# Down projection of a decoder layer's MLP: seven block products in four chunks in place of eight

## The chip, the cores and the metric

The kernel runs on one core of one Trainium2 chip. The metric is the device time of one execution in microseconds (us). The core has a matrix engine (TensorE, PE in the profile; PEld are its weight loads), VectorE (DVE), ScalarE (ACT), GpSimd (POOL) and a queue engine that issues the transfers (SyncE, SP; SPq is its queue). Engines run their own instructions in order and wait for each other through semaphores.

## The reference, cut to what matters

One layer of a hybrid decoder: retention and latent attention branches, merged by gates, then a squared-ReLU MLP with a residual. There are 520 tokens to finish (512 of the prompt, 8 of running sequences); the model width is 1024 and the MLP's inner width 4096. Everything is float32. The change touches only the last of these lines:

```
h = h + (mixed @ lp['w_out']).astype(h.dtype)
u = jax.nn.relu(rms_norm(h, lp['norm_ffn']) @ lp['w_up'])
return h + ((u * u) @ lp['w_down']).astype(h.dtype)
```

The kernel takes the norm's factor out of the product: relu is homogeneous, so with g the norm's gain the MLP's part is relu((h*g) @ w_up) squared, times w_down, times 1/(mean of h squared + eps). The factor is per token and is applied at the end.

## The kernel before, in words

Tokens lie along the free dimension, features along the 128 partitions. To keep float32 accuracy every operand is split in two float32r parts, hi (a copy, rounded) and lo (the operand less hi), and every product is three: hi by hi, hi by lo, lo by hi. The lo part of the activations and the hi and lo parts of the weights are made on the fly.

All dense products of the end of the kernel run through one helper, `Chain`, over a list of `Linear` stages. A stage is a loop over pairs of weight tiles of 128 output features (1024 by 128 values, 512 KB). For each tile SP loads it into `ring.raw[s]` (`Chain.fetch`, two buffers), ScalarE copies it to `ring.hi[s]` (`Chain.hi`), VectorE subtracts to `ring.lo[s]` (`Chain.lo`), and TensorE runs 48 matmuls (8 blocks of the contracted dimension, three products, two token halves `b` of 260 columns) into `ps[s]`, all recorded at L1669. ScalarE, VectorE and GpSimd then take the result out.

`feed_forward` gives the chain four stages: up (16 tiles of inner features), down (8 output tiles, each from two weight tiles, `s` = 0 and 1, of 1024 inner features), up again for the other 2048 inner features, down again. After an up tile ScalarE makes the relu (`rl`, L2331) and its square as `u_hi` (L2333), VectorE squares once more (L2337) and subtracts to `u_lo` (L2340). After a down tile VectorE adds the PSUM to `m.acc` (`y_sum`, L2346 and L2349); in the second down stage it also multiplies with the norm's factor `m.rx` (L2354) and adds the residual `m.h` (`x_again`, L2356), and SP stores the tile (L2365, L2369). The norm's factor is made from one product with ones (L2314) and a reciprocal on VectorE (L2322) at the start of the first down stage.

The two stages ahead of this, `mix` and `out`, end with `m.h`; GpSimd sums its squares there (L2282, L2284).

## Time and profile before

| | |
|---|---|
| Time of the kernel, three runs | 1371.47, 1373.81 (median), 1375.22 us |
| Profiled execution: span from first to last instruction | 1370.9 us |
| Its own time beyond the span | none is listed apart from the span |
| Busy share over the span | PE 98%, DVE 55%, ACT 45%, POOL 20% |
| Mean granted TensorE clock | 0.998 of full speed |
| MLP, from its first to its last matmul | 999.2 to 1366.1 us |

Start times are us from the first instruction. Matmuls are pipelined: one shows a duration of about 0.28 us, but the next starts 0.12 us after it, so TensorE's pace is read from start to start or from the busy time of a stretch and its count. "128x260" is partitions by elements per partition. What stands in brackets behind a row of the timeline is the idle time of the engine ahead of it and who ended it.

### The profile page before, as it was taken

The page shows a single profiled execution, that of the slowest core. Times are in us where ns is not written, and L with a number is a line of the kernel's source. Part 1 is how long each engine was busy: PE and PEld are TensorE (multiplying, and loading weights), DVE is VectorE, ACT ScalarE, POOL GpSimd, SP SyncE. Part 2 cuts the span into 40 slices and gives each one's busy share as a digit, 9 for nine tenths or more (in the row PEclk, how much of TensorE's full clock was granted, in tenths as well). Part 3 has the DMA queues.
Part 4 walks back from the last instruction along what each step waited for, and adds up shares of the span by engine and source line. Part 5 has one row for each costly group of instructions (what it writes and reads, how often), then busy time and mean ns, then how long its engine had stood idle before and what let it go on. Part 6 is the DMA issues. An engine that isn't in the chain of part 4 may idle for free.

```text
span 1370.9 us, 31598 instructions
## 1 busy us (share of the span) xinstructions
PE 1348.6 (98%) x11139; PEld 1286.7 (94%) x11139; DVE 758.2 (55%) x1477; ACT 611.7 (45%) x1505; POOL 277.4 (20%) x469
## 2 busy tenths in 40 slices
PE   7999999999999999999999999999999999999998
PEld 7878888999998999999988889899999999999998
DVE  5775555456746657557465656555654533344443
ACT  5643343465655656556534555422233311233211
POOL 0510000355545545555400000000410000000000
PEclk9999999999999999999999999999999999999999
DMA  6033221565646556556454544333232222222232
GB/s 245 20 110 116 72 71 56 181 175 159 186 139 182 161 152 185 158 167 181 128 175 162 208 168 161 111 117 117 91 101 90 94 96 91 82 90 93 94 114 84
DMA packets 110333, 177.59 MB, mean 130 GB/s; under 512 B 13185, under 2 KB 84162, under 8 KB 108482
## 3 DMA queue, kind: packets, MB, share of 16 engines
q1 hardware_dynamic: 110210, 176.05, 40.4%
q8 instruction: 65, 1.06, 0.3%
q14 instruction: 58, 0.48, 0.1%
HBM read 163.98 MB, written 11.89 MB: 128 GB/s over the span
## 4 chain that ended last, share of the span: by engine, by line
PE 86%; issue 2%; SPq 1%; DVE 1%; ACT 0%; DMA 0%; POOL 0%; ACTq 0%; POOLq 0%; DVEq 0%
PE ps L1669 35%; PE ps L1382 25%; PE ps L1843 10%; PE ps L659 5%; PE ps L1408 2%; PE ps L725 1%; PE ps L745 1%; PE ps L1894 1%; PE ps L1883 1%; PE ps L1398 1%; SPq L1001 1%; PE ps L735 1%; PE ps L1897 1%; SPq L997 1%; PE ps L1390 0%
## 5 line engine op out<-in xcount | busy, mean ns | idle before, releaser
L1382 PE MATMUL ps<-wq_hi,ct_hi 128*128 128x260 f32 x1024 | 301.4, 294 | 1.4 <-POOL ct_lo L1064 1.4
L1382 PE MATMUL ps<-wq_hi,ct_lo 128*128 128x260 f32 x1024 | 289.5, 283 | 0.0
L1382 PE MATMUL ps<-wq_lo,ct_hi 128*128 128x260 f32 x1024 | 289.3, 283 | 0.0
L1229 DVE TENSOR_REDUCE k_sums<-k_squares 128x8 f32<-128x512 f32 (+1 forms) x256 | 175.2, 684 | 174.2 <-ACT k_squares L1127 171.7
L1064 POOL TENSOR_TENSOR ct_lo<-ct_raw,ct_hi 128x256 fp32r<-128x256 f32 x256 | 188.9, 738 | 357.5 <-ACT ct_hi L1120 197.4
L1127 ACT ACTIVATE k_squares<-ps 128x512 f32<-128x512 f32 x256 | 153.2, 598 | 169.6 <-PE ps L1382 165.5
L1382 PEld LDWEIGHTS ps<-wq_hi,ct_hi 128*128 128x128 f32 x1024 | 193.2, 189 | 4.9 <-issue 3.8
L1382 PEld LDWEIGHTS ps<-wq_lo,ct_hi 128*128 128x128 f32 x1024 | 193.2, 189 | 0.0
L1382 PEld LDWEIGHTS ps<-wq_hi,ct_lo 128*128 128x128 f32 x1024 | 192.6, 188 | 0.0
L1564 ACT ACTIVATE ring_hi<-ring_raw 128x1024 fp32r<-128x1024 f32 x88 | 89.1, 1013 | 164.7 <-PE ps L1669 122.3
L1569 DVE TENSOR_TENSOR ring_lo<-ring_raw,ring_hi 128x1024 fp32r<-128x1024 f32 x88 | 110.4, 1254 | 25.0 <-ACT ring_hi L1564 23.6
L1843 PE MATMUL ps<-x_hi,ring_hi 128*128 128x260 f32 x384 | 113.2, 295 | 1.4 <-DVE gates L2070 1.4
L1843 PE MATMUL ps<-x_lo,ring_hi 128*128 128x260 f32 x384 | 108.5, 283 | 0.0
L1843 PE MATMUL ps<-x_hi,ring_lo 128*128 128x260 f32 x384 | 108.4, 282 | 0.0
L1120 ACT ACTIVATE ct_hi<-ct_raw 128x256 fp32r<-128x256 f32 x256 | 107.1, 419 | 2.0 <-DMA ct_raw<-in_ct 2.0
L1669 PE MATMUL ps<-u_lo,ring_hi 128*128 128x260 f32 x512 | 103.1, 283 | 0.0
L1669 PE MATMUL ps<-x_lo,ring_hi 128*128 128x260 f32 x512 | 103.1, 283 | 0.0
L1669 PE MATMUL ps<-x_hi,ring_lo 128*128 128x260 f32 x512 | 102.6, 282 | 0.0
L1669 PE MATMUL ps<-u_hi,ring_lo 128*128 128x260 f32 x512 | 102.6, 282 | 0.0
L1669 PE MATMUL ps<-u_hi,ring_hi 128*128 128x260 f32 x512 | 102.5, 281 | 0.0
L1669 PE MATMUL ps<-x_hi,ring_hi 128*128 128x260 f32 x512 | 102.3, 281 | 0.0
L1843 PEld LDWEIGHTS ps<-x_hi,ring_hi 128*128 128x128 f32 x384 | 72.3, 188 | 8.1 <-issue 7.4
(329 smaller groups left out, 2906.3 us busy)
## 6 DMA issues: line engine op xcount, KB each, us to landing
ct_raw<-in_ct SPq DMA_DIRECT2D x256, 144.0 KB, 2.4
c_values<-in_c SPq DMA_DIRECT2D x256, 128.0 KB, 2.4
ring_raw<-in_wmain SPq DMA_DIRECT2D x40, 512.0 KB, 3.8
ring_raw<-in_up SPq DMA_DIRECT2D x32, 512.0 KB, 3.2
ring_raw<-in_down SPq DMA_DIRECT2D x32, 512.0 KB, 3.4
z_scratch<-z_staged SPq DMA_DIRECT2D x16, 268.0 KB, 4.2
z<-z_scratch SPq DMA_DIRECT2D x4, 1072.0 KB, 7.0
state_new<-in_state SPq DMA_DIRECT2D x4, 1024.0 KB, 4.9
```

The costliest lines, as they stand in the source:

```text
L659: mm = nc.tensor.matmul(self.ps[3][:, b, 0:HT], w[:, k, :], x[:, k, b * HT:(b + 1) * HT], start=(k == 0 and j == 0), stop=(k == KD - 1 and ...
L725: nc.tensor.matmul(to[:, a:e], q, k[0:QK, a:e], start=True, stop=False)
L1064: nc.gpsimd.tensor_tensor(ctl[:, j, :], ct[:, half, j, 0:KVL], cth[:, j, :].bitcast(F32), ALU.subtract).then_inc(ct_lo, 1)
L1120: nc.scalar.activation(cth[:, j, :], ct[:, half, j, 0:KVL], ACT.Copy).then_inc(ct_hi, 1)
L1127: nc.scalar.activation(k2[:, j].rearrange("p b h d -> p b (h d)"), d[:, :, 0:4 * ND], ACT.Square).then_inc(sq_done, 1)
L1229: dve.tensor_reduce(to, k2[:, j].rearrange("p b h d -> p (b h) d"), AX.X, ALU.add).then_inc(red_done, 1)
L1382: mm = nc.tensor.matmul(k_ps[j % 2][:, f, 0:WQN], ch[:, j, r * P:(r + 1) * P], of_sequence(w, b)[:, r, f, :], start=(r == 0 and x == 0), s ...
L1408: nc.tensor.matmul(acc_ps[32 * j:32 * j + 32, 0:KVL + 1], pall[:, GP * g + j, :], cv[x2][:, GP * g + j, :], start=(g == 0), stop=False, sk ...
L1564: self.nc.scalar.activation(ring.hi[s][:, 0:nk, :], ring.raw[s][:, 0:nk, :], ACT.Copy).then_inc(ring.hi_done, 1)
L1569: self.nc.vector.tensor_tensor(ring.lo[s][:, 0:nk, :], ring.raw[s][:, 0:nk, :], ring.hi[s][:, 0:nk, :].bitcast(F32), ALU.subtract).then_in ...
L1669: mm = nc.tensor.matmul(ps[s][:, b, 0:half], w[:, k, :], x(k)[:, skip + b * half:skip + (b + 1) * half], start=(k == 0 and j == 0), stop=( ...
L1843: mm = nc.tensor.matmul(ps[3][:, b, 0:HF], w[:, k, :], x[:, k, N_META + b * HF:N_META + (b + 1) * HF], start=(k == 0 and j == 0), stop=(k ...
```

## The change

The product of w_down and the squared relu is cut in blocks of two by two: output features in two halves, inner features in four chunks of 1024, each of two halves of 512, tokens in the two halves of 260. Each chunk is done in the seven products of the Strassen-Winograd scheme, `p1` to `p7`, in place of eight. For that

- the weights need three sums per unit (a unit `v` is one chunk's blocks for one pair of output tiles, 16 units, 1 MB of weights each): `s1` and `s3` on GpSimd, over raw weights that stay in the buffer, `s2` and `s4` on VectorE; all seven weight operands are then split in hi (ScalarE) and lo (VectorE, over the raw weights);
- the activations need four sums per pair of up tiles (`u_parts`), on VectorE; ScalarE squares the relu in float32, and seven parts are split in hi and lo;
- a product is 12 matmuls of 260 columns into one half bank; `p6`, `p7`, `p4` accumulate over `p1`, and `p3` over `p5`, and VectorE adds the bank into `m.h` after each product (`take`), so that a later product into that bank waits until the earlier state of it was read;
- GpSimd multiplies the residual `m.h` in place with the mean square in the first chunk, the products are added into it, and one multiplication with the inverse gives the output; `m.acc` is gone;
- the order is up (8 tiles), down (4 units), four times, written out without loops; the weights of a unit have two buffers (`raw[0]`, `raw[1]`), each filled by two transfers of 512 KB, of which the first waits for `p5` and the second for `p4` of the unit two before.

```

```diff
+CHUNKS, UNITS, KB = 4, 4, 4
+PRODUCTS = {"p1": ("a11", 0), "p2": ("a12", 2), "p3": ("s4", 3), "p4": ("a22", 6), "p5": ("s1", 1), "p6": ("s2", 4), "p7": ("s3", 5)}
+def product_order():
+    out = []
+    for v in range(CHUNKS * UNITS):
+        if v % UNITS == 0:
+            out += [(v, "p1"), (v, "p5")]
+        if v % UNITS < UNITS - 1:
+            out += [(v, "p2"), (v, "p3"), (v, "p6"), (v + 1, "p1"), (v, "p7"), (v + 1, "p5"), (v, "p4")]
+        else:
+            out += [(v, "p6"), (v, "p2"), (v, "p7"), (v, "p3"), (v, "p4")]
+    return out
...
+    def bank(self, v, name):
+        x = v % 2
+        return {"p1": self.ps[2][:, x, 0:HF], "p6": self.ps[2][:, x, 0:HF], "p7": self.ps[2][:, x, 0:HF], "p4": self.ps[2][:, x, 0:HF],
+                "p2": self.ps[x][:, 0, 0:HF], "p5": self.ps[3][:, x, 0:HF], "p3": self.ps[3][:, x, 0:HF]}[name]
...
+    def fetch(self, sp, t):
+        ring, s = self.ring, t % 2
+        sp.wait_ge(ring.lo_done, self.base + t - 1)
+        sp.dma_start(ring.raw[s][:], self.m.d_up[t]).then_inc(ring.loaded[s], 16)
+    def load(self, sp, v):
+        x = v % 2
+        for half in range(2):
+            self.produced(sp, v - 2, ("p5", "p4")[half])
+            sp.dma_start(self.raw[x][:, 2 * half:2 * half + 2, :], self.m.d_down[v][:, 2 * half:2 * half + 2, :]).then_inc(self.loaded[x], 16)
+    def sync(self, sp):
+        sp.wait_ge(self.ring.product, self.base - 8)
+        self.load(sp, 0)
+        for t in (2, 3):
+            self.fetch(sp, t)
+        self.load(sp, 1)
+        for c in range(CHUNKS):
+            if c:
+                self.load(sp, UNITS * c)
+                self.load(sp, UNITS * c + 1)
+            for t in range(2 * UNITS * c + 4, min(2 * UNITS * (c + 1) + 4, 2 * UNITS * CHUNKS)):
+                self.fetch(sp, t)
+            self.load(sp, UNITS * c + 2)
+            self.load(sp, UNITS * c + 3)
...
+        def up(t):
+            q, s = divmod(t, 2)
+            act.wait_ge(ring.product, self.base + t + 1)
+            nc.scalar.activation(self.rl[s][:], self.ps[s][:, :, 0:HF], ACT.Relu).then_inc(self.relu, 1)
+            act.wait_ge(self.relu, t + 1)
+            if q:
+                act.wait_ge(self.parts, 4 * q)
+                act.wait_ge(self.u_lo, 3 * q - 2 + s)
+            to = w[:, 0:8:7, :] if s == 0 else w[:, 2:4, :]
+            nc.scalar.activation(to, self.rl[s][:], ACT.Square).then_inc(self.sq, 1)
+        def split_up(t):
+            s, g = t % 2, self.base + t
+            act.wait_ge(ring.loaded[s], 8 * (g - s) + 16)
+            act.wait_ge(ring.product, g - 1)
+            nc.scalar.activation(ring.hi[s][:], ring.raw[s][:], ACT.Copy).then_inc(ring.hi_done, 1)
...
+        def split_first(v):
+            act.wait_ge(self.pool_done, self.pool_count(v) + 2)
+            self.produced(act, v - 1, "p5")
+            nc.scalar.activation(w1[:, 0:2, :], self.raw[v % 2][:, 0:2, :], ACT.Copy).then_inc(self.w_hi, 1)
+        def split_a12(v):
+            act.wait_ge(self.loaded[v % 2], 32 * (v // 2) + 32)
+            self.produced(act, v - 1, "p2")
+            nc.scalar.activation(w1[:, 2, :], self.raw[v % 2][:, 2, :], ACT.Copy).then_inc(self.w_hi, 1)
+        def split_sums(v):
+            act.wait_ge(self.dve_sums, 2 * v + 2)
+            self.produced(act, v - 1, "p3")
+            self.produced(act, v - 1, "p6")
+            nc.scalar.activation(w1[:, 3:5, :], self.sums[:], ACT.Copy).then_inc(self.w_hi, 1)
+        def split_last(v):
+            act.wait_ge(self.pool_done, self.pool_count(v) + 2)
+            self.produced(act, v - 1, "p4")
+            nc.scalar.activation(w2[:], self.raw[v % 2][:, 3:5, :], ACT.Copy).then_inc(self.w_hi, 1)
...
+            for v in range(UNITS * c + 1, UNITS * c + UNITS):
+                split_first(v)
+                split_a12(v)
+                split_sums(v)
+                split_last(v)
...
+        def sum_s2(v):
+            dve.wait_ge(self.pool_done, self.pool_count(v) + 1)
+            dve.wait_ge(self.loaded[v % 2], 32 * (v // 2) + 32)
+            self.produced(dve, v - 1, "p6")
+            raw = self.raw[v % 2]
+            nc.vector.tensor_tensor(self.sums[:, 1, :], raw[:, 3, :], raw[:, 4, :], ALU.add).then_inc(self.dve_sums, 1)
+        def sum_s4(v):
+            self.produced(dve, v - 1, "p3")
+            dve.wait_ge(self.dve_sums, 2 * v + 1)
+            nc.vector.tensor_tensor(self.sums[:, 0, :], self.raw[v % 2][:, 2, :], self.sums[:, 1, :], ALU.subtract).then_inc(self.dve_sums, 1)
+        def split_first(v):
+            dve.wait_ge(self.w_hi, 4 * v + 1)
+            nc.vector.tensor_tensor(self.lo[v % 2][:, 0:2, :], self.raw[v % 2][:, 0:2, :], self.h1[:, 0:2, :].bitcast(F32), ALU.subtract).then_inc(self.w_lo, 1)
...
+        def take(v, name, r, half):
+            tile = v % UNITS + UNITS * r
+            of = m.h[:, tile, N_META + half * HF:N_META + half * HF + HF]
+            dve.wait_ge(self.prod, self.place[v, name])
+            if (tile, half) in self.counted:
+                dve.wait_ge(self.read, self.counted[tile, half])
+            else:
+                dve.wait_ge(self.pool_done, 2 + KD)
+            nc.vector.tensor_tensor(of, self.bank(v, name), of, ALU.add).then_inc(self.read, 1)
+            self.counted[tile, half] = self.reads().index((v, name)) + 1
+        def scale(v, r):
+            tile = v % UNITS + UNITS * r
+            for half in range(2):
+                dve.wait_ge(self.read, self.counted[tile, half])
+            of = m.h[:, tile, N_META:T]
+            nc.vector.tensor_tensor(of, of, real(m.rx), ALU.mult).then_inc(self.y_done, 1)
...
+                    if t + 2 < 2 * UNITS * CHUNKS and last:
+                        split_up(t + 2)
+                    if t == 1:
+                        dve.wait_ge(self.prod, 1)
+                        nc.vector.tensor_scalar(self.ms[:], ps[3][:, :, 0:HF], 1.0 / D, EPS, ALU.mult, ALU.add).then_inc(self.mean_done, 1)
+                        dve.wait_ge(self.mean_done, 1)
+                        nc.vector.reciprocal(halves(real(m.rx)), self.ms[:]).then_inc(self.y_done, 1)
+                    if t == 2 * UNITS * c + 3:
+                        sum_s2(UNITS * c)
+                        sum_s4(UNITS * c)
+                        split_first(UNITS * c)
+                    if t == 2 * UNITS * c + 4:
+                        split_a12(UNITS * c)
+                        split_sums(UNITS * c)
+                    if t == 2 * UNITS * c + 5:
+                        split_last(UNITS * c)
+            first = UNITS * c
+            take(first, "p1", 0, 0)
+            take(first, "p5", 1, 1)
+            for v in range(first, first + UNITS - 1):
+                split_first(v + 1)
+                take(v, "p2", 0, 0)
+                take(v, "p3", 0, 1)
+                take(v, "p6", 0, 1)
+                sum_s2(v + 1)
+                sum_s4(v + 1)
+                take(v + 1, "p1", 0, 0)
+                split_a12(v + 1)
+                take(v, "p7", 1, 1)
+                split_sums(v + 1)
+                take(v + 1, "p5", 1, 1)
+                if c == CHUNKS - 1:
+                    if v == first:
+                        dve.wait_ge(self.y_done, 1)
+                    scale(v, 0)
+                take(v, "p4", 1, 0)
+                split_last(v + 1)
+                if c == CHUNKS - 1:
+                    scale(v, 1)
...
+        def sums(v):
+            x = v % 2
+            raw = self.raw[x]
+            pool.wait_ge(self.loaded[x], 32 * (v // 2) + 32)
+            self.produced(pool, v - 2, "p7")
+            nc.gpsimd.tensor_tensor(raw[:, 4, :], raw[:, 1, :], raw[:, 0, :], ALU.subtract).then_inc(self.pool_done, 1)
+            pool.wait_ge(self.pool_done, self.pool_count(v) + 1)
+            nc.gpsimd.tensor_tensor(raw[:, 1, :], raw[:, 1, :], raw[:, 3, :], ALU.add).then_inc(self.pool_done, 1)
+        sums(0)
+        pool.wait_ge(self.mean_done, 1)
+        pool.wait_ge(m.hg_hi, KD)
+        pool.wait_ge(m.hg_lo, KD)
+        pool.wait_ge(m.sq_sum, KD)
+        for k in range(KD):
+            of = m.h[:, k, N_META:T].rearrange("p (b n) -> p b n", b=2)
+            nc.gpsimd.tensor_tensor(of, of, self.ms[:], ALU.mult).then_inc(self.pool_done, 1)
+        for v in range(1, CHUNKS * UNITS):
+            sums(v)
...
+        def product(v, name):
+            c = v // UNITS
+            operand, of = PRODUCTS[name]
+            hi, lo = self.weights(v, operand)
+            group = {"a11": 1, "s1": 1, "a12": 2, "s4": 3, "s2": 3, "a22": 4, "s3": 4}[operand]
+            pe.wait_ge(self.w_lo, 4 * v + group)
+            if name == "p1":
+                self.taken(pe, v - 2, "p4")
+            if name == "p5":
+                if v == 0:
+                    pe.wait_ge(self.mean_done, 1)
+                self.taken(pe, v - 2, "p3")
+            if name == "p2":
+                self.taken(pe, v - 2, "p2")
+                pe.wait_ge(self.relu, 2 * UNITS * (c + 1) - 1 + v % 2)
+            if name == "p6":
+                self.taken(pe, v, "p1")
+            if name == "p7":
+                self.taken(pe, v, "p6")
+            if name == "p4":
+                self.taken(pe, v, "p7")
+            if name == "p3":
+                self.taken(pe, v, "p5")
+            part = 0 if of < 2 else 1 if of < 4 else 2
+            to = self.bank(v, name)
+            for j in range(KB):
+                if v % UNITS == 0:
+                    pe.wait_ge(self.u_lo, 3 * (KB * c + j) + part + 1)
+                for n, (a, x) in enumerate(((hi, self.uh), (hi, self.ul), (lo, self.uh))):
+                    mm = nc.tensor.matmul(to, a[:, j * P:(j + 1) * P], x[:, j, of, :],
+                                          start=(j == 0 and n == 0 and name in ("p1", "p2", "p5")), stop=False, skip_group_check=True)
+            mm.then_inc(self.prod, 1)
+        for c in range(CHUNKS):
+            for t in range(2 * UNITS * c, 2 * UNITS * (c + 1)):
+                up(t)
+                if t == 1:
+                    mean_square()
...
```

## Rows read from the trace of the kernel before

**Rows 1.** The page: busy time by engine (part 1), chain's shares by engine (part 4).
```profile
PE 1348.6 (98%) x11139; PEld 1286.7 (94%) x11139; DVE 758.2 (55%) x1477; ACT 611.7 (45%) x1505; POOL 277.4 (20%) x469
...
PE 86%; issue 2%; SPq 1%; DVE 1%; ACT 0%; DMA 0%; POOL 0%; ACTq 0%; POOLq 0%; DVEq 0%
```

**Rows 2.** Chain that ended last, from 980 us on: start, us, what.
```profile
1091.75 274.32 PE ps L1669 x2304
...
1366.10 0.71 DVE y_sum L2349
...
1367.57 0.70 DVE y_sum L2356
```

**Rows 3.** Windows: first up and first down stage; the heading names the columns.
```profile
core 0: us, PE busy (x) PEld busy (x) DVE busy (x) ACT busy (x) POOL busy (x), PEclk, DMA share, GB/s
999.20:1091.40 92.20, 92.20 (x774) 92.11 (x774) 43.29 (x48) 35.08 (x48) 2.70 (x2) 1.00 0.28 96
1091.40:1183.10 91.70, 91.70 (x771) 91.67 (x770) 35.26 (x35) 17.61 (x18) 0.00 (x0) 1.00 0.28 93
```

**Rows 4.** Timeline of TensorE, a gate product: first and last of 26 rows.
```profile
699.74 0.28 PE L1843 MATMUL ps<-x_lo,ring_hi 128*128 128x260 f32 x1
...
702.75 0.28 PE L1843 MATMUL ps<-x_hi,ring_lo 128*128 128x260 f32 x1
```

**Rows 5.** Single tiles, VectorE and ScalarE: ns min/median/max, first and last start.
```profile
L2070 DVE TENSOR_TENSOR gates<-ps,rms_x x32: 416/422/430, 689.3 to 884.6; 128x260 f32<-128x260 f32 x32
...
L2322 DVE RECIPROCAL rms_x<-rms_x x1: 3403/3403/3403, 1095.0 to 1095.0; 128x520 f32<-128x520 f32 x1
...
L2331 ACT ACTIVATE relu<-ps x32: 603/605/606, 1005.2 to 1274.7; 128x520 f32<-128x520 f32 x32
L2333 ACT ACTIVATE u_hi<-relu x32: 637/639/642, 1005.9 to 1275.3; 128x520 f32 x24, 128x520 fp32r<-128x520 f32 x8
...
L1569 DVE TENSOR_TENSOR ring_lo<-ring_raw,ring_hi x88: 683/1225/2325, 881.0 to 1356.9; 128x1024 fp32r<-128x1024 f32 x80, 128x512 fp32r<-128x512 f32 x8
L2340 DVE TENSOR_TENSOR u_lo<-u_sq,u_hi x32: 699/700/701, 1006.6 to 1276.0; 128x520 f32 x24, 128x520 fp32r<-128x520 f32 x8
```

**Rows 6.** Transfers issued between 1277 and 1280 us: KB, us to landing.
```profile
ring_raw<-in_down SPq DMA_DIRECT2D x1, 512.0 KB, 3.3
```

**Rows 7.** Timeline of SP and ScalarE around a pair of loads.
```profile
1288.64 0.36 SPq L2365 DMA_DIRECT2D out_y<-y_sum  x1
1289.55 0.94 SPq L1558 DMA_DIRECT2D ring_raw<-in_down  x2
...
1293.66 1.06 ACT L1564 ACTIVATE ring_hi<-ring_raw 128x1024 fp32r<-128x1024 f32 x1 [6.42 <-DMA ring_raw<-in_down]
```

**Rows 8.** Single tiles, GpSimd: columns as in rows 5.
```profile
L1064 POOL TENSOR_TENSOR ct_lo<-ct_raw,ct_hi x256: 724/734/1466, 252.0 to 680.0; 128x256 fp32r<-128x256 f32 x128
...
L2282 POOL TENSOR_TENSOR h_square<-x_again x7: 1052/1053/1055, 966.0 to 1000.4; 128x520 f32 x6, 128x520 f32<-128x520 f32 x1
```

**Rows 9.** Timeline of GpSimd and VectorE, the last tile of `m.h`.
```profile
1001.56 1.65 POOL L2284 TENSOR_TENSOR h_square_sum<-h_square_sum,h_square 128x520 f32<-128x520 f32 x1
...
1001.97 2.33 DVE L1569 TENSOR_TENSOR ring_lo<-ring_raw,ring_hi 128x1024 fp32r<-128x1024 f32 x1
```

**Rows 10.** Windows around the granted clock; columns as in rows 3.
```profile
231.40:235.00 3.60, 3.60 (x33) 3.60 (x32) 3.10 (x13) 0.00 (x0) 0.00 (x0) 1.00 0.00 0
...
236.50:240.00 3.50, 3.50 (x19) 3.50 (x18) 1.72 (x4) 0.32 (x1) 0.00 (x0) 0.51 0.00 0
240.00:242.00 2.00, 2.00 (x18) 2.00 (x18) 1.28 (x3) 0.94 (x2) 0.00 (x0) 1.00 0.35 137
...
117.00:120.00 3.00, 1.26 (x11) 1.09 (x12) 2.93 (x11) 0.85 (x3) 0.00 (x0) 1.00 0.57 131
...
1369.75:1371.00 1.25, 0.00 (x0) 0.00 (x0) 0.00 (x0) 0.00 (x0) 0.00 (x0) 0.50 0.10 37
```

**Rows 11.** Timeline of TensorE behind that idle time.
```profile
118.74 0.32 PE L745 MATMUL ps<-probs_t_even,v_tok 128*64 128x128 f32 x1 [2.01 <-ACT probs_t L832]
```

More of the change, by code:

```diff
@@ L1826, in sync @@
         self.after.sync(sp)
+        self.after.feed.sync(sp)
     def tensor(self, pe, close, half_free, keys_free):
@@ L1952, in tensor @@
         self.after.tensor(pe, (self.xr_done, 2 * RH))
+        self.after.feed.tensor(pe)
     def split_hi(self, act, g):
@@ L2052, in scalar @@
         self.after.scalar(act)
+        self.after.feed.scalar(act)
     def vector(self, dve, close):
@@ L2180, in vector @@
         self.after.vector(dve)
+        self.after.feed.vector(dve)
     def gpsimd(self, pool):
         self.after.gpsimd(pool)
+        self.after.feed.gpsimd(pool)
 def mix_branches(nc, m, ps, ring):
@@ L2191, in mix_branches @@
     m.h = x = p("x_again", [P, KD, T])
[L2192 removed]
+    oth = p("o_mla_hi", [P, KD // 2, T], F32R)
     assert p.at <= m.end
@@ L2287, in mix_branches @@
                  ready=lambda pe, s, k: pe.wait_ge(mix_lo, k + 1), skip=N_META)
[L2288 removed]
+    m.hg_hi, m.hg_lo = hg_hi, hg_lo
     return [mix, out]
[L2292 to L2376 removed]
@@ L2443, in program @@
     stages = mix_branches(nc, m, ps, ring)
-    more, finish.sp_end = feed_forward(nc, m, ps, ring)
-    finish.stages += stages + more
+    finish.stages += stages
+    finish.feed = FeedForward(nc, m, ps, ring, finish.start + 24, ring.emptied_by[0])
+    finish.then = Linear(1, lambda i, s: m.d_up[s], (KD, KD), None)
     decode_attention(nc, m, ps, ring, att, heads)
@@ L2533 @@
            ("reto", _tiles(a(w_ret_o)[0])), ("mlao", _tiles(a(w_mla_o)[0])), ("out", _tiles(a(w_out)[0])), ("up", _tiles(a(w_up)[0])),
-           ("down", np.stack([_tiles(part) for part in a(w_down)[0].reshape(4, D, D)]).reshape(2, 2, KD, P, KD, P)),
+           ("down", a(w_down)[0].reshape(4, 4, 2, P, 2, 4, P).transpose(0, 5, 3, 2, 4, 1, 6).reshape(16, P, 4, 4 * P)),
            ("state", a(state_ret)[0].transpose(1, 2, 0, 3)), ("rot", _rotary())]
```

275 lines of the change are left out of this document (198 added, 77 removed).

## Prediction

> **What bounds the kernel now.** I read the page's first part, then the chain of work that ended last, then the windows of the four MLP stages. TensorE is busy 98% of the span and the chain is 86% TensorE [rows 1]. In the MLP it is more than that: from 980 us to the last matmul the chain never leaves TensorE, 2304 matmuls of the last three stages follow each other in 274.32 us [rows 2], and a stage of 768 matmuls shows PE busy for all of its 92 us while VectorE is busy for 35 to 43 us, ScalarE for 17 to 35 us and the transfers for a quarter of the time [rows 3]. So time here is matmuls times pace, 274.32 / 2304 = 0.119 us, plus whatever stops TensorE; today nothing does. The reader should see two things: a matmul saved is worth 0.119 us, and every wait the change adds on TensorE is paid in full.
>
> **The change part by part.** My sum is made against the profiled execution: 1370.9 us of span, no time being listed apart from it. The median of the runs is 2.9 us above it; I add that at the end.
>
> *Matmuls removed.* Up keeps 32 x 48. Down had 16 weight tiles x 48 in each of two stages, 1536; it becomes 16 units x 7 products x 12 = 1344. The shapes stay (128x128 weights, 260 columns). One thing is new: twelve matmuls in a row go to one half bank, where before they took turns between two. The gate product of an earlier stage writes one half bank 24 times in a row: 25 starts in 3.01 us, 0.120 each [rows 4]: no price. 192 x 0.119 = **-22.9 us**. A product takes 12 x 0.119 = 1.43 us, a unit 10.0 us.
>
> *The end.* Behind the last matmul stood three VectorE operations of 0.70 us and a store [rows 2]. Now a take and a multiplication, on 260 columns each. VectorE does 260 columns out of PSUM in 0.42 us [rows 5]. 2.2 - 0.9 = **-1.3 us**; the store is as large as before.
>
> *The refill of the weights.* This is the wait that the change adds. Unit v+2 reuses the buffer of unit v. Its second half is asked for when `p4` of v is done, and `p1` of v+2 comes only three products later (`p2`, `p3`, `p6` of v+1): 36 x 0.119 = 4.29 us of cover. Under that cover must fit, one after another:
> - the drain of the last matmul, 0.28 - 0.12 = 0.16 us [rows 4];
> - the landing. One 512 KB load lands in 3.3 us [rows 6], two issued together take longer: issued at 1289.55, the first is taken up at 1293.66, 4.1 us [rows 7]. Here they are together: SP's next instruction, the first half of the following unit, waits for `p5` of v+1, which is done ahead of `p4` of v. Only the last refill of all is alone;
> - both GpSimd sums, since ScalarE's `split_first` waits for both though `p1` needs neither. GpSimd subtracts 256 columns from two tensors in 0.73 us; squaring 520 columns of one tensor takes 1.05 us [rows 8]. 512 columns from two tensors: not below 1.05, and at a slope of 2 ns per column 0.73 + 0.51 = 1.24 us, which I take because it has two inputs; above, 1.65 us, which GpSimd took for 520 columns while VectorE held it up [rows 9]. Two: 2.48 us;
> - ScalarE's copy of 1024 columns, 1.06 us [rows 7], VectorE's subtraction of 1024, 1.22 us [rows 5], and five handovers of some 0.05 us (the chain shows 0.02 to 0.03 [rows 2]).
>
> 0.16 + 4.1 + 2.48 + 1.06 + 1.22 + 0.25 = 9.27 us, less the cover 4.29: TensorE stands still for 5.0 us. ScalarE's and VectorE's other work is not in this chain's way: VectorE sits at `split_first` with the takes of `p2` and `p3` queued behind it, and nobody needs these soon. Units 0 and 1 of a chunk escape, because their refill is asked for in the chunk before and has the up tiles (46 us) as cover; units 2 and 3 of all four chunks pay. 7 x 5.0 + 4.1 (the last, landing 3.3) = **+39.1 us**.
>
> *From up to down.* `p3` of a chunk's first unit accumulates over `p5` and so waits until VectorE has read it, and VectorE reads `p1` and `p5` behind the parts of the last up tile and behind a weight tile of the next chunk. From the end of that up tile: drain 0.16, relu 0.60, square 0.64 [rows 5], three sums of 260 columns 1.26, ScalarE's copy of 780 columns about 0.85 and of the weight tile 1.06, VectorE's subtraction 1.22, two takes 0.84, seven handovers 0.42: 7.05 us, against `p1`, `p5`, `p2` of 4.29: 2.75 us. The last chunk has no next weight tile: 1.4 us. 3 x 2.75 + 1.4 = **+9.7 us**. Before, the next stage read the activations tile by tile and lost nothing.
>
> *The first chunk.* VectorE makes the mean (520 columns, 0.70 us) and the reciprocal (3.40 us) behind tile 1 [rows 5]; both were there before, but under a stage with room. GpSimd's eight passes over the residual, some 1.24 us each, now run beside VectorE. The trace prices that: beside a GpSimd addition VectorE's subtraction of 1024 columns took 2.33 us and not 1.22, ending 1.09 us after GpSimd [rows 9]: they take turns. Over tiles 2 to 5 (22.9 us) VectorE has two pairs of tiles at 6.5 us (two weight tiles 2.44, four sums 1.68, the lo parts 2.4), the 4.1 us, unit 0's first operations 2.6 us, and 9.9 us of GpSimd in its way: 29.6 us. 6.7 us too many; I take **+6 us**, between 0 (if they slip between each other) and 10.
>
> *Small waits.* After a refill VectorE has the takes, two sums and `split_a12` in a row, 4.2 us, just about three products; `p4` then waits some 0.1 us, `p7` of a last unit 0.2, of the very last, behind the multiplications, 1.0: **+2 us**. Else VectorE has 8.6 us per unit (three subtractions of 1024, three operations of 512 at 0.68 [rows 5], seven takes) under 10.0. The split of the parts, ScalarE's 3.8 us per unit and the 1 MB per unit are off the path.
>
> *The clock.* After 3.6 us of 33 matmuls of few columns the granted clock fell from 2.4 to 1.2 GHz and stayed there from 236.5 to 239.9 us: 19 matmuls in 3.5 us, where the next 2.0 us held 18 [rows 10], so 1.4 us were lost. It reads 0.50 again at 1369.75 us, 3.7 us after the last matmul [rows 2, 10]; an idle time of 2.01 us left it at full speed [rows 10, 11]. Stalls of 4.1 and 5.0 us lie past both: I take one fall at each, 8 x 1.4 = **+11.2 us**, between none and twice that. The Trainium skill (TensorE: Matmul & The Clock Gate, section Why this matters for your kernels) speaks against the change here: it wants no long idle gap between bursts of matmuls, because the next burst then starts at the lower clock. By that rule the sum is the one below; if the falls stay out, it is 11 us less.
>
> -22.9 - 1.3 + 39.1 + 9.7 + 6 + 2 + 11.2 = +43.8: a span of 1414.7 us, and with the 2.9 us **1417.6 us**. Slower by 3.2%; about 0.3% is what a measurement of this kernel can tell from no change.
>
> **Rivals.**
> - *The stalls come, the clock stays.* 1417.6 - 11.2 = 1406 us. For it: the one fall in mid-kernel came 1.5 us into full work, behind 3.6 us of weak work, not in an idle time [rows 10]. Against: at the end of the kernel 3.7 us without a matmul were enough [rows 10].
> - *A shorter refill*: both halves land in 3.3 us each, GpSimd's sums take 1.05 us, the first chunk loses nothing, no falls. 1406 - 5.6 - 3 - 6 = 1391 to, with half of it, 1398 us. The 4.1 us is of a pair that followed a store by 0.9 us [rows 7].
> - *The refill fits under its cover* (the other side): then 39 and 11 us go, 1417.6 - 50.3 = 1367 us, faster by 0.5%. It decides where the chain falls below some 5.2 us, 0.9 us of stall at eight places. Against it: a landing of 3.3 us with two sums at 1.05, 1.06 and 1.22 is 7.7 us already.
> - *VectorE becomes the bound.* With GpSimd's 2.5 us in its way it has 11.1 us per unit against 10.0. It shows only where the refill does not: 16 x 1.1 in place of 50.3: 1385 us.
> - *Fewer matmuls at a slower pace.* If products into one half bank ran 0.017 us slower each, the 22.9 us would be gone: 1440 us. [rows 4] speak against it.
>
> **How the numbers follow.** Forecast 0.58, clock stays 0.20, shorter refill 0.12, slower pace 0.04, VectorE 0.03, fits 0.03. The likeliest case gives 1417.6 us. Lower bound: no falls, shorter refill, free first chunk, 1391; upper: falls at twice the price (+11) and sums of 1.65 us (+7), 1436. Leaving 2 in 10 out: **1396 to 1431**; the forecast's own range is 1406 to 1431. Faster: the case in which the refill fits, 0.03. Within 0.3%: between that and VectorE, 0.03. Slower 0.94.
>
> **What would show it.** TensorE's waits should name VectorE's `down_lo` eight times for 4 to 5 us, in pairs 14 to 15 us apart, ahead of `p1` of units 2 and 3 of each chunk; ScalarE ahead of it waits for GpSimd, and GpSimd for `down_raw`'s landing, near 4.1 us seven times and 3.3 once. TensorE should run 2880 matmuls of the MLP at 0.119 us outside the stalls, with `p3` late by 2 us at four places. The granted clock should read 0.5 for some 3.4 us after each long stall. The forecast is wrong if GpSimd starts on `down_raw` well ahead of `p1` of the unit before, if its sums run far below 1 us, or if TensorE's long waits name anything else.

## The result and the profile after

The changed kernel takes 1422.3 us (median of four runs, 1419.3 to 1424.4) beside 1372.6 us for the kernel before on the same chip: a ratio of 1.036, with a 95% interval of 1.0336 to 1.038. The forecast was 1417.6 us in a range of 1396 to 1431.

The page of the changed kernel, busy time by engine and the chain's shares by engine, to be laid beside [rows 1]:

```profile
PE 1351.4 (95%) x10947; PEld 1286.1 (91%) x10947; DVE 842.1 (59%) x1663; ACT 665.9 (47%) x1585; POOL 332.4 (23%) x509
...
PE 83%; DVE 3%; DMA 2%; issue 2%; POOL 2%; ACT 1%; ACTq 0%; DVEq 0%; POOLq 0%
```

TensorE has 192 matmuls fewer and yet is busy longer, 1351.4 against 1348.6 us; that alone says that some of them ran slowly. And the chain now goes through DMA, GpSimd, ScalarE and VectorE, where before, in the MLP, it hardly left TensorE [rows 2]. From its first to its last matmul the MLP takes 416.9 us (997.15 to 1414.03), before it took 366.9.

What TensorE waited for in the MLP (waiting line, who ended the wait, then us in total, times, longest):

```profile
PE ps L2732 <- DVE down_lo L2543: 38.5, 8, 5.3
PE ps L2732 <- issue: 6.8, 4, 2.0
PE ps L2693 <- DVE ring_lo L2510: 2.3, 1, 2.3
PE ps L2732 <- DVE x_again L2567: 0.6, 1, 0.6
```

L2732 is the matmul of a block product, L2693 that of an up tile. The first row is the refill of the weights (L2543 is VectorE's `split_first`), the second the way from up to down, the third the first chunk, the fourth one late take at the end: 48.2 us together. The chain of waits through the first refill of the first chunk (start, us, what) shows what the first row is made of:

```profile
1063.52 3.61 DMA down_raw<-in_down
...
1067.19 1.28 POOL down_raw L2659
...
1068.55 1.27 POOL down_raw L2661
...
1069.84 1.06 ACT down_hi L2456
...
1070.93 1.24 DVE down_lo L2543
...
1072.21 8.69 PE ps L2732 x48
```

Between two TensorE pieces stand a landing, two GpSimd sums, a copy and a subtraction, one after another, exactly the chain that the prediction laid out. The seven refills that are followed by another land in 3.61 to 4.46 us (mean 3.96), the last one in 4.57. That last one is not alone, as the prediction took it to be: SP issues the first stores of the output right behind it, four of 260 KB while it lands (start, us, what; then KB each and median us to landing):

```profile
1388.33 0.33 SPq L2398 DMA_DIRECT2D down_raw<-in_down  x1
1388.70 0.43 SPq L2418 DMA_DIRECT2D out_y<-x_again  x1
...
out_y<-x_again SPq DMA_DIRECT2D x4, 260.0 KB, 4.5
down_raw<-in_down SPq DMA_DIRECT2D x1, 512.0 KB, 4.6
```

The last piece is the second finding: 48 matmuls took 8.69 us and not 5.7. The windows say why (us, then busy time and count of PE, PEld, DVE, ACT, POOL, then the granted clock): the first row lies behind the first chunk's wait, the next two are the end of that stall and what follows it, the last two a whole up stage and a whole down stage:

```profile
1030.25:1033.75 3.50, 3.50 (x19) 3.50 (x18) 3.46 (x5) 0.74 (x1) 0.15 (x1) 0.51 0.50 150
...
1071.25:1078.25 7.00, 6.04 (x28) 6.04 (x29) 4.76 (x10) 1.23 (x2) 0.00 (x0) 0.51 0.00 0
1078.25:1082.25 4.00, 4.00 (x35) 4.00 (x34) 2.16 (x4) 1.06 (x1) 0.00 (x0) 1.00 0.09 15
...
1105.77:1151.49 45.72, 45.72 (x387) 45.72 (x385) 25.91 (x37) 24.77 (x35) 2.58 (x2) 1.00 0.28 85
1151.49:1208.36 56.87, 45.55 (x339) 44.78 (x337) 30.71 (x51) 14.67 (x17) 7.63 (x6) 0.88 0.24 81
```

Behind the stall the clock is granted at the lower of its two levels, 1.2 GHz, and 28 matmuls need the time of 50. The up stage runs as in [rows 3]: full, full clock, 0.119 us per matmul. The down stage has 11.3 us of idle time and a mean clock of 0.88. In the MLP the clock reads 0.5 for 58 us: 6.8 us at each of the eight refills and 3.4 us behind the first chunk's wait.

### The profile page after: what moved, and what is told of

It reads as the page before. It is cut to its first block, busy times and chain, and to the rows that moved or that the text cites. A ratio compares the mean times of both kernels' runs of the same rounds, so it can differ in the third digit from the quotient of the medians.

```text
span 1417.5 us, 31057 instructions
## 1 busy us (share of the span) xinstructions
PE 1351.4 (95%) x10947; PEld 1286.1 (91%) x10947; DVE 842.1 (59%) x1663; ACT 665.9 (47%) x1585; POOL 332.4 (23%) x509
## 4 chain that ended last, share of the span: by engine, by line
PE 83%; DVE 3%; DMA 2%; issue 2%; POOL 2%; ACT 1%; ACTq 0%; DVEq 0%; POOLq 0%
PE ps L1382 26%; PE ps L2693 12%; PE ps L2732 10%; PE ps L1844 9%; PE ps L1669 8%; PE ps L659 6%; DMA down_raw<-in_down 2%; PE ps L1408 2%; PE ps L725 1%; PE ps L745 1%; POOL down_raw L2659 1%; POOL down_raw L2661 1%; DVE down_lo L2543 1%; PE ps L1895 1%; PE ps L1398 1%
## 5 line engine op out<-in xcount | busy, mean ns | idle before, releaser
L1064 POOL TENSOR_TENSOR ct_lo<-ct_raw,ct_hi 128x256 fp32r<-128x256 f32 x256 | 188.8, 738 | 356.4 <-ACT ct_hi L1120 196.9
L2732 PE MATMUL ps<-u_hi,down_hi 128*128 128x260 f32 x448 | 136.6, 305 | 46.0 <-DVE down_lo L2543 38.5
L2732 PEld LDWEIGHTS ps<-u_hi,down_hi 128*128 128x128 f32 x448 | 93.0, 208 | 49.0 <-DVE down_lo L2543 40.1
L2732 PE MATMUL ps<-u_lo,down_hi 128*128 128x260 f32 x448 | 134.4, 300 | 0.0
L2693 PE MATMUL ps<-x_hi,ring_hi 128*128 128x260 f32 x512 | 103.3, 283 | 2.3 <-DVE ring_lo L2510 2.3
L2693 PE MATMUL ps<-x_lo,ring_hi 128*128 128x260 f32 x512 | 103.8, 284 | 0.0
L2693 PE MATMUL ps<-x_hi,ring_lo 128*128 128x260 f32 x512 | 103.2, 283 | 0.0
L2659 POOL TENSOR_TENSOR down_raw<-down_raw 128x512 f32<-128x512 f32 x16 | 21.6, 1348 | 328.4 <-DMA down_raw<-in_down 328.4
L2732 PE MATMUL ps<-u_hi,down_lo 128*128 128x260 f32 x320 | 98.1, 306 | 0.0
L2732 PEld LDWEIGHTS ps<-u_lo,down_hi 128*128 128x128 f32 x448 | 93.0, 208 | 0.0
## 6 DMA issues: line engine op xcount, KB each, us to landing
ring_raw<-in_wmain SPq DMA_DIRECT2D x40, 512.0 KB, 4.1
ring_raw<-in_up SPq DMA_DIRECT2D x32, 512.0 KB, 3.6
down_raw<-in_down SPq DMA_DIRECT2D x32, 512.0 KB, 4.5
```

What stands on the lines that cost most here:

```text
L1064: nc.gpsimd.tensor_tensor(ctl[:, j, :], ct[:, half, j, 0:KVL], cth[:, j, :].bitcast(F32), ALU.subtract).then_inc(ct_lo, 1)
L2659: nc.gpsimd.tensor_tensor(raw[:, 4, :], raw[:, 1, :], raw[:, 0, :], ALU.subtract).then_inc(self.pool_done, 1)
L2693: mm = nc.tensor.matmul(ps[s][:, b, 0:HF], a[:, k, :], x[:, k, N_META + b * HF:N_META + (b + 1) * HF], start=(k == 0 and j == 0), stop=(k ...
L2732: mm = nc.tensor.matmul(to, a[:, j * P:(j + 1) * P], x[:, j, of, :], start=(j == 0 and n == 0 and name in ("p1", "p2", "p5")), stop=False, ...
```

## The experiments

Three questions: is the refill the chain that the prediction says, what does the clock cost, and do the smaller terms have the causes that it gave them? The times of before on the experiments' chips were 1374.1 to 1374.6 us; ratios are to these.

**e1: `p1`'s weights don't wait for the sums.** `a11` is split alone as soon as the first half has landed, each half of a load has its own semaphore, and VectorE takes `p1` and `p7` ahead of its sums.

```diff
-        def split_first(v):
-            act.wait_ge(self.pool_done, self.pool_count(v) + 2)
-            self.produced(act, v - 1, "p5")
-            nc.scalar.activation(w1[:, 0:2, :], ...)
+        def split_a11(v):
+            act.wait_ge(self.loaded[v % 2][0], 16 * (v // 2) + 16)
+            self.produced(act, v - 1, "p1")
+            nc.scalar.activation(w1[:, 0, :], ...)
+        def split_s1(v):
+            act.wait_ge(self.pool_done, self.pool_count(v) + 2)
+            ...
```

> ScalarE and VectorE split the first weight block by itself as soon as the first half of the unit has landed, so that p1 waits neither for the second half nor for GpSimd's sums; s1 is split by itself behind the second sum; each half of a load has a semaphore of its own; VectorE's takes of p1 and p7 move ahead of its two sums. Theory (the refill chain of 8.7 to 9.5 us under a cover of 4.3 us stops TensorE at p1 of units 2 and 3, and the stalls drop its clock): the chain now ends in p5, two products later, without GpSimd's first sum and with 512 columns in place of 1024 on ScalarE and VectorE, about 7.1 us under 7.15 us; TensorE's waits at p1 go (38.5 us), the granted clock stays at 2.4 GHz in the down stages (about 21 us), and up to 0.5 us is left at each p5: 1363 to 1367 us. Rival (VectorE with GpSimd in its way, 11.1 us of work a unit, is the bound behind the refill): 1380 to 1385 us, TensorE waiting for VectorE in every unit. Rival (the stall is only moved, to p5): 1400 us or more.

Measured: 1390.6 us, ratio 1.0125 (1.0109 to 1.014), 32 us less than the changed kernel. The waits, and VectorE's and GpSimd's operations where they come from:

```profile
PE ps L2751 <- DVE down_sums_lo L2566: 8.3, 4, 2.3
PE ps L2751 <- issue: 6.8, 4, 2.0
PE ps L2751 <- DVE down_lo L2562: 6.1, 8, 0.8
...
1169.01 1.30 POOL L2677 TENSOR_TENSOR down_raw<-down_raw 128x512 f32<-128x512 f32 x1 [3.02 <-PE ps L2751]
1169.25 1.61 DVE L2543 TENSOR_TENSOR down_sums<-down_raw 128x512 f32<-128x512 f32 x1
```

The 38.5 us at `p1` are gone: the chain through the second half's landing and both sums was the cause. Some 14 us came back elsewhere: L2566 is the split of the sums, L2562 that of `a12`, both late because VectorE's sum for `s2`, 0.68 us by itself in the changed kernel, started 0.24 us behind a GpSimd sum and ended 0.55 us after it. So the full size of the expectation was missed, and what came in between is neither the old refill nor VectorE's total, but an order of operations, which e6 tests.

**e2: matmuls that keep TensorE busy in the stall.** 32 matmuls into an unused half bank ahead of `p1` of units 2 and 3.

```diff
+            if name == "p1" and v % UNITS >= 2:
+                for _ in range(32):
+                    nc.tensor.matmul(ps[0][:, 1, 0:HF], m.xh[:, 0, N_META:N_META + P], ...)
```

> 32 matmuls whose result nobody reads (260 columns, into a half bank that the down stage leaves free) are put ahead of the wait of p1 of units 2 and 3 of each chunk, 3.8 us at full pace in stalls of 4.4 to 5.3 us. Theory (about 5.9 us at 1.2 GHz behind each stall, 27 matmuls at 0.217 in place of 0.119 us, 2.6 us lost each): the clock stays up, the stalls end when they did, 8 x 2.6 = 21 us less: 1401 us. Rival (the slow matmuls behind a stall have another cause, such as their weights just written): no change, 1422 us.

Measured: 1406.6 us, ratio 1.0238 (1.0222 to 1.0253), with the refill as long as before: 32 x 0.119 = 3.8 us of filling at each of the eight places and 7.9 us of waits, some 38 us together. First the waits, then the window of the first `p1` in place of the one at 0.51 above:

```profile
PE ps L2736 <- DVE down_lo L2543: 7.9, 8, 1.4
...
1076.39:1086.60 10.21, 10.21 (x85) 10.21 (x86) 6.74 (x12) 2.12 (x2) 0.10 (x1) 1.00 0.30 88
```

So 16 us of the loss (17.3 us of the MLP) are the clock's alone: the same waits for data, with TensorE doing useless work in them, cost that much less. 3.4 us at half clock remain, behind the first chunk's wait.

**e3: the two loads apart.** The first half of a refill waits for `p3` in place of `p5`, so it is no longer issued beside the second half of the refill before.

```diff
-            self.produced(sp, v - 2, ("p5", "p4")[half])
+            self.produced(sp, v - 2, ("p3", "p4")[half])
```

> The first half of a unit is asked for behind p3 in place of p5 of the unit two before, three products later, so that it no longer follows the critical second half of the unit ahead by 0.4 us. Theory (the landing of 4.0 to 4.6 us is that of two loads that share the queues; alone 3.3): the chain is 0.7 to 1.2 us shorter at seven places, the stalls sum up to 31 to 33 us in place of 38.5, the clock falls as before: 1415 to 1417 us. Rival (the landing does not depend on the load behind it): 1422 us.

Measured: 1419.3 us (1419.1 to 1425.4), ratio 1.0345 (1.0326 to 1.0365); the MLP is 1.4 us shorter and the refill's waits are 36.9 us, where 31 to 33 were expected. The interval overlaps that of the changed kernel, so the difference is shown by the profile alone. The landings in the chain, the second refill and the last:

```profile
1081.67 3.65 DMA down_raw<-in_down
...
1388.18 4.61 DMA down_raw<-in_down
```

Seven of eight land in 3.63 to 3.84 us, mean 3.72. With the next load 2.9 us behind in place of 0.4, a landing is 0.2 us shorter on average, most of it in the second refill of a chunk (4.0 to 4.5 us before). A landing of 3.3 us [rows 6] is not reached here. The last refill takes 4.6 us again; no load follows it, but the output's stores do, the first 0.4 us behind it as in the changed kernel. That they are what holds it up is likely, but no run moves them.

**e4: without the residual's passes.** GpSimd's eight passes are left out.

```diff
-        for k in range(KD):
-            of = m.h[:, k, N_META:T].rearrange("p (b n) -> p b n", b=2)
-            nc.gpsimd.tensor_tensor(of, of, self.ms[:], ALU.mult).then_inc(self.pool_done, 1)
```

> GpSimd's eight passes over the residual are left out, so the residual enters the output without the factor that they bring. Theory (VectorE and GpSimd take turns, the first chunk's up tiles are late by one wait of 2.3 us, and the clock is at 1.2 GHz from 1030.25 to 1033.75 us behind it): both go, about 4 us less: 1418 us. The forecast had 6 us for it. Rival (the passes lie beside other work and cost nothing): 1422 us.

Measured: 1419.0 us (1414.2 to 1420.5), ratio 1.0316 (1.03 to 1.0333). The 2.3 us wait is gone from the list, so the passes are its cause. The stretch at half clock behind it is not gone, one now stands behind the next wait, that of 2.0 us on the way from up to down:

```profile
1055.25:1058.75 3.50, 3.50 (x19) 3.50 (x18) 0.85 (x3) 0.00 (x0) 0.00 (x0) 0.52 0.72 281
```

**e5: the first unit's takes earlier.** At the last up tile of a chunk VectorE takes `p1` and `p5` ahead of the third split of u and of the next weight tile.

```diff
                     else:
                         split_u(q, 1)
+                        if last:
+                            take(UNITS * c, "p1", 0, 0)
+                            take(UNITS * c, "p5", 1, 1)
                         split_u(q, 2)
...
-            take(first, "p1", 0, 0)
-            take(first, "p5", 1, 1)
```

> The changed kernel with one edit: at the last up tile of a chunk VectorE takes the first unit's p1 and p5 out of PSUM right after the second split of u, ahead of the third split of u and of the next ring split. Theory: the four waits of about 2 us at p3 of a chunk's first unit (6.8 us in all, for which the chain of waits names only issue) end when VectorE has taken p5, whose half bank p3 writes to; p5's take now stands 1.5 us of VectorE's own work earlier. Expected: these waits fall from 6.8 us to under 1 us, nothing else moves, about 1416 us against 1422. Rival, TensorE's own issue is what it waits for: 6.8 us stay, about 1422. Rival, the clock takes it back (a stretch at half rate after some other wait, as when the residual's passes were left out): a gain of 3 us or less, about 1419.

Measured: 1411.6 us, ratio 1.0276 (1.0257 to 1.0296). All of TensorE's waits in the MLP:

```profile
PE ps L2733 <- DVE down_lo L2543: 39.1, 8, 5.4
PE ps L2694 <- DVE ring_lo L2510: 2.8, 2, 2.3
PE ps L2733 <- DVE x_again L2567: 0.6, 1, 0.6
```

The row of 6.8 us that named only "issue" is gone, so it was the take of `p5`. The gain, 10.7 us, is more than any of the three expectations: the time at half clock in the MLP fell from 58 to 34 us, with the refill's stalls as long as before. Behind six of the eight it now lasts 3.4 us, behind two still 6.8. It is also gone behind the first chunk's wait of 2.3 us, though that wait is as long as before and stands ahead of every operation that was moved. First a window behind that wait, then two behind the first refill's stall:

```profile
1033.00:1037.00 4.00, 4.00 (x33) 4.00 (x34) 3.96 (x5) 1.65 (x3) 1.10 (x1) 1.00 0.41 133
...
1073.25:1076.50 3.25, 3.25 (x16) 3.25 (x17) 2.65 (x7) 0.83 (x1) 0.00 (x0) 0.50 0.00 0
...
1076.75:1080.25 3.50, 3.50 (x32) 3.50 (x31) 2.21 (x4) 0.00 (x0) 0.00 (x0) 1.00 0.02 5
```

So the length of a wait alone doesn't say what the clock does behind it, and not all of the 24 us can be put down to the edit. Most of them come with it: the mean clock of the four executions is 0.983 to 0.985, that of the changed kernel's four 0.976 to 0.978 and that of e8's, on e5's chip, 0.977 to 0.978. How the edit does it is not shown.

**e6: e1 in another order.** The sum for `s2` stands right behind the take of `p6`, ahead of GpSimd's next sum.

```diff
                 take(v, "p6", 0, 1)
+                sum_s2(v + 1)
+                split_s1(v + 1)
                 take(v + 1, "p1", 0, 0)
-                split_s1(v + 1)
-                take(v, "p7", 1, 1)
-                sum_s2(v + 1)
                 sum_s4(v + 1)
                 split_a12(v + 1)
+                take(v, "p7", 1, 1)
+                split_sums(v + 1)
                 take(v + 1, "p5", 1, 1)
-                split_sums(v + 1)
```

> The kernel of e1 with VectorE's order in a unit changed: the sum for s2 stands right behind the take of p6, so ahead of GpSimd's s3 of the unit after next, which starts when p7 ends; then the split of s1, the take of p1, the sum for s4, the split of a12, the take of p7, the split of the sums. Theory: in e1 what was left (8.3 us at p6 of a chunk's last unit, 6.1 us at p2, and the stretches at half clock behind the former) is an order in which VectorE starts the sum for s2 just after GpSimd took the shared access, 1.61 us in place of 0.6, with a12 and the sums behind it. VectorE is busy 8.1 of 10 us in a unit, so it has room. Expected: both waits under 2 us together, about 1372 us (1369 to 1377) against 1390.6. Rival, VectorE's total work with GpSimd's two sums is the bound whatever the order: waits of the same size at other products, 1386 or more. Rival, GpSimd's s1 sum, which now meets the sum for s2, holds it just as long: half of it back, about 1381.

Measured: 1377.5 us, ratio 1.0029 (1.0018 to 1.0041). Both waits that it aimed at are gone, and the time at half clock in the MLP went from 17.1 to 3.4 us. In their place stand nine waits of 9.6 us in all for a take, so the time just misses the 1369 to 1377 us that were expected.

**e7: e6, the takes of e5, the reciprocal a chunk later.**

```diff
+                    if t == 2 * UNITS + 1:
                         nc.vector.reciprocal(halves(real(m.rx)), self.ms[:])
```

> The kernel of e6 with the takes of e5 and with VectorE's reciprocal (3.40 us) moved from the first chunk's second up tile to the second chunk's. Nothing is left out: 192 matmuls fewer, and no long wait. Expected by the sum of the parts: 1372 less 6 of the transitions less 2.3 and 1.6 of the first chunk's wait and its clock, about 1362 us; by the sum from the kernel before (22.9 us of matmuls and 1.3 of the end less, waits of under 5 us more) 1350 to 1356. Either is faster than the kernel before (1374.5), which would show that the block form is worth its matmuls once the refills are out of the way. Rival, VectorE as the bound: 1375 or more.

Measured: 1369.7 us, ratio 0.9964 (0.995 to 0.9977): faster than the kernel before, with every operation of the change in it, but less than expected. The timeline of GpSimd, VectorE and TensorE at one of the nine waits:

```profile
1161.07 1.83 POOL L2679 TENSOR_TENSOR down_raw<-down_raw 128x512 f32<-128x512 f32 x1 [1.65 <-PE ps L2753]
...
1161.85 1.59 DVE L2562 TENSOR_TENSOR down_lo<-down_raw,down_hi 128x512 fp32r<-128x512 f32 x1
1163.36 0.42 DVE L2581 TENSOR_TENSOR x_again<-ps,x_again 128x260 f32<-128x260 f32 x1
...
1163.93 0.36 PE L2753 MATMUL ps<-u_hi,down_hi 128*128 128x260 f32 x1 [1.36 <-DVE x_again L2581]
```

The split of `a12` takes 1.59 us in place of 0.69 because GpSimd's `s3` is running, the take of `p7` stands behind it, and `p4` needs that take.

**e8: the reciprocal alone, later.** The reciprocal's move of e7, by itself, on the changed kernel.

> The changed kernel with one edit: the reciprocal of the mean square (3.40 us of VectorE) stands behind the second chunk's second up tile instead of the first chunk's. Theory: the 2.3 us wait for the ring's split in the first chunk, and the 3.5 us at half clock behind it, come from VectorE's backlog of the reciprocal and of operations that wait for GpSimd's eight passes; without the 3.40 us the backlog is worked off before TensorE needs the split. Expected: the wait gone or under 0.5 us, about 1418 us against 1422 (2.3 and some 1.6 of the clock), less if a later wait takes the stretch at half clock over, as when the passes were left out (1419). Rival, GpSimd's passes alone hold VectorE back: the wait stays at 2 us, 1422.

Measured: 1422.6 us, ratio 1.0354 (1.0335 to 1.0372), no difference, and 2.9 us of waits in the first chunk against 2.3. The theory fell and its rival holds: the reciprocal does no harm. In the changed kernel it ran beside the passes, in its usual time [rows 5], and nothing was gained by taking it away: VectorE now sits idle for 2.3 us in its place, until ScalarE's next result comes, and then meets the passes all the same. First the changed kernel, then e8:

```profile
1014.50 3.40 DVE L2602 RECIPROCAL rms_x<-mean_square 128x520 f32<-128x520 f32 x1
1014.54 12.21 POOL L2670 TENSOR_TENSOR x_again<-x_again,mean_square 128x520 f32<-128x520 f32 x8 [9.85 <-DVE mean_square L2600]
...
1024.07 1.52 DVE L2520 TENSOR_TENSOR u_parts<-u_parts 128x260 f32<-128x260 f32 x1
```

```profile
1019.44 0.67 DVE L2514 TENSOR_TENSOR u_parts<-u_parts 128x260 f32<-128x260 f32 x1 [2.28 <-ACT u_parts L2435]
...
1020.39 1.97 DVE L2510 TENSOR_TENSOR ring_lo<-ring_raw,ring_hi 128x1024 fp32r<-128x1024 f32 x1 [0.28 <-ACT ring_hi L2441]
```

**e9: e7 with `p7` taken first and GpSimd's `s3` later.**

```diff
                 sum_s4(v + 1)
+                take(v, "p7", 1, 1)
                 split_a12(v + 1)
-                take(v, "p7", 1, 1)
...
-            self.produced(pool, v - 2, "p7")
+            self.produced(pool, v - 2, "p4")
```

> The kernel of e7 with two moves: VectorE takes p7 before it splits a12, and GpSimd's s3 of the unit after next starts at the end of p4 instead of p7. Theory: what is left in e7's down projection (9.7 us in nine waits for a take) is TensorE at p4 waiting for the take of p7, which stands behind a split of a12 that GpSimd's s3 holds up (1.59 us in place of 0.69). With the take first and GpSimd out of the way these waits should fall below 2 us; with what a wait costs beyond its length (about 0.3 us each in e7) that is 8 to 10 us, so 1359 to 1363 us against 1369.7. Rival, VectorE's total is what binds: the waits move to p1 or p3 of the next unit at the same size, 1367 or more. Rival, the later s3 is late for the next unit's sums: waits for the sums' split of over 5 us, 1366 or more.

Measured: 1359.7 us, ratio 0.9897 (0.9881 to 0.9914). The nine waits are gone; what is listed is 3.0 us in the first chunk and 0.6 us elsewhere. Which of the two moves did it is not separated.

**e10: e9 with the passes spread over the first chunk.**

```diff
         for k in range(KD):
+            pool.wait_ge(self.ring.lo_done, self.base + 4 + 3 * k // 4)
             of = m.h[:, k, N_META:T].rearrange("p (b n) -> p b n", b=2)
```

> The kernel of e9 with GpSimd's eight passes over the residual spread over the first chunk's up tiles: pass k waits until VectorE has split one more of the ring's tiles (three splits for every four passes). Theory: in e7 and e8 the waits for the ring's split in the first chunk (3.0 and 2.9 us) stay when the reciprocal goes, because the eight passes run in one piece of 12.4 us and each holds one VectorE operation for about 1.1 us; in pieces VectorE works off its backlog between them. Expected: these waits under 0.7 us, 2 to 3 us less than e9. Rival, VectorE has no room in the first chunk however they are placed: 2 to 3 us of waits stay at other tiles, no difference to e9.

Measured: 1357.1 us (1354.5 to 1358.0), ratio 0.987 (0.985 to 0.9889), the best version here: 17 us faster than the kernel before. Its interval overlaps that of e9, so the 2.5 us between them are only shown by the profile, where the MLP is 350.1 us against 352.2 and the waits for `ring_lo` are gone. All its waits in the MLP, and its second up and down stage, to be laid beside the two stages of the changed kernel above:

```profile
PE ps L2754 <- DVE u_lo L2536: 1.0, 1, 1.0
PE ps L2754 <- DVE down_lo L2557: 0.3, 1, 0.3
PE ps L2754 <- DVE x_again L2581: 0.3, 1, 0.3
...
1092.10:1137.82 45.72, 45.72 (x386) 45.72 (x385) 29.03 (x39) 25.02 (x36) 2.56 (x2) 1.00 0.29 86
1137.82:1178.55 40.73, 40.69 (x339) 40.46 (x337) 31.21 (x54) 14.99 (x20) 7.74 (x6) 1.00 0.33 113
```

The same 336 matmuls of a down stage take 40.73 us in place of 56.87, with TensorE busy for 40.69 us in place of 45.55.

## Why the prediction was right, point by point

It was right in the sign, in the mechanism and nearly in the time. A good part of the closeness is luck: its four terms for waits are together 8.6 us too large, its term for the clock some 9 us too small, and these cancel. Against the kernel before, the MLP grew by 50.0 us, the end shrank by 1.3 us, and the work ahead of the MLP ran 2 us shorter in this execution, which is no part of the change: a span of 1417.5 us against 1370.9.

| Term | predicted | measured | from |
|---|---|---|---|
| matmuls | -22.9 | -22.9 | 192 at 0.119; the same 0.119 in the up stage |
| end | -1.3 | -1.3 | last matmul to end: 3.5 us, before 4.8 |
| refills | +39.1 | +38.5 | waits after |
| up to down | +9.7 | +6.8 | waits after, cause by e5 |
| first chunk | +6 | +2.3 | waits after, cause by e4 |
| small waits | +2 | +0.6 | waits after |
| clock | +11.2 | about +20 | see below |

The measured column leaves 4.7 us of the 50.0 less 1.3 without a name. An estimate puts 2.2 us of them on the 14 waits: idle time is counted from the end of a matmul's 0.28 us, 0.16 us later than the next one would have started [rows 4]. The rest is open; matmuls that start a little later than every 0.119 us, as in e10's down stages, would fit.

- **Matmuls.** They are saved, and twelve in a row into one half bank cost next to nothing: e10 needs 40.73 us for a down stage where 336 x 0.119 is 40.0. Its MLP of 350.1 us is 16.8 us below the 366.9 before; of the 6.1 us that are missing to 22.9, 1.6 are listed waits and some 2.8 those 0.7 us in four stages, if the others are like this one; the rest is open.
- **Refill.** Right piece by piece: landing 3.96 us on average (predicted 4.1), sums 1.28 and 1.27 (1.24 each), copy 1.06, subtraction 1.24 (1.22). Only the last landing was wrong, 4.57 us for a predicted 3.3: it isn't alone, the output's stores follow it. e1 shows that no piece had to be faster: `p1` needs neither the second half of the load nor the sums, and the wait for these was the whole stall.
- **Up to down.** The cause is right (e5), the size too high by a third: 2.0 us at three chunks, 0.8 at the last, for 2.75 and 1.4. From the end of the up tile's matmuls to `p3` it took some 6.3 us for a predicted 7.05: steps that were summed overlap, as ScalarE's copy of the weight tile (from 1051.52, 1.04 us) does with VectorE's last subtraction for u (from 1051.65, 0.97 us).
- **First chunk.** VectorE and GpSimd take turns as [rows 9] said: a sum of 260 columns takes 1.52 us beside a pass and 0.42 without. But the backlog of 6.7 us counted the reciprocal as 3.40 us in VectorE's way, and e8 shows that it costs nothing there. The Trainium skill (SBUF — State Buffer, section Who interferes with whom) has the rule for that: outside VectorE's two-port modes, one of its instructions with at most one input from SBUF doesn't contend with GpSimd, one with two contends with a GpSimd instruction that reads SBUF, and whoever is first has the ports for the whole instruction. The trace agrees: the reciprocal, with one input, kept its 3.40 us beside the passes, and in e10 a take, with one input in PSUM, needed 0.43 us in the middle of a GpSimd sum:

```profile
1154.86 1.28 POOL L2682 TENSOR_TENSOR down_raw<-down_raw 128x512 f32<-128x512 f32 x1 [2.49 <-DMA down_raw<-in_down]
...
1155.31 0.43 DVE L2581 TENSOR_TENSOR x_again<-ps,x_again 128x260 f32<-128x260 f32 x1 [0.58 <-PE ps L2754]
```

- **Clock.** This is the step that was mis-sized: one fall per long stall was right, 1.4 us lost at each was too little. The stretch of [rows 10] lasted 3.4 us, here it is 6.8 us at each refill, of which some 6 have work. A down stage is busy for 45.55 us where e10 is busy for 40.69, so some 2.4 us are lost per stall, 19 in the eight, and some 1.5 more in the first chunk (3.4 us at 0.217 in place of 0.119 us), behind a wait of 2.3 us that was not expected to move the clock at all. By e2 it is 17 us in the eight. The slower work also puts the two stalls of a chunk 17.0 to 17.4 us apart, for a predicted 14 to 15. The rule of the Trainium skill that the prediction cites (TensorE: Matmul & The Clock Gate, section Why this matters for your kernels), no long idle gap between bursts of matmuls, holds here for all eight stalls. Waits of 2.0 and 2.3 us, shorter than the gaps that it warns of, can be followed by the lower clock too (e4); there the measurement decides.
- **Rivals.** The clock did not stay, the refill was not the shorter one and did not fit, the pace did not fall by the 0.017 us that would have cost the gain. VectorE as the bound shows once the refill is gone, as the prediction says, but not as a sum: e1, e6 and e9 have the same operations on it, and 1390.6, 1377.5 and 1359.7 us come mostly from their order and GpSimd's (e9 also has the takes of e5, which remove 6.8 us of waits that e6 still has).

Open are two things: why a stretch at half clock lasts 3.4 us in some places and 6.8 in others, or follows a wait of 2.3 us in one run and not in another, and whether the stores alone make the last refill land in 4.6 us. A third weight buffer, which might take the refill off the path without any new order, wasn't tried.

## What to carry to other kernels

A scheme that saves matmuls must be priced with its refill: write the chain from the product that frees a buffer to the product that reads it again, as here 8.7 to 9.7 us against 4.3 us of cover, and ask of every wait in it whether the reader needs that operand. Where two engines share access to SBUF, the order of their operations within a unit is worth as much as the operations: nearly the same operations took 1422 and 1357 us. And a stall costs more than its length, since what follows it may run at half the clock.

## What the runs showed of the hardware that was not expected

- Behind a stall of 4.4 to 5.3 us the granted clock read 0.5 for 3.4 or 6.8 us, and matmuls of 260 columns started every 0.217 us in place of 0.119. Behind waits of 2.0 to 2.3 us it could do so for 3.4 us (e4, e1) or not (e5), and behind two waits of 1.3 and 1.7 us in the first chunk of e7 it did not.
- With four waits of 6.8 us in all removed, the time at half clock in the MLP was 24 us shorter, though in the changed kernel all of that time lay behind other waits (e5); why is open.
- A 512 KB load landed in 3.6 to 3.8 us with the next load 2.9 us behind it (e3), in 3.6 to 4.5 us with one 0.4 us behind it (the changed kernel), and in 4.6 us with four stores of 260 KB behind it (both).
